# A streaming encoder layer on eight cores: the opening takes v of two blocks first and their heads 0 to 2 by turns

### Which function is being tuned?

```
h = rms_norm(x, norm_in_w) @ w_in              # 1024 -> 5648
u, v, g, z, xbc, dt_raw = split(h)             # 1024 each, xbc 1536, dt 16
vn = layer_norm(v);  mixed = W_mask[head] @ vn (per 128 positions) + bs
a_out = (u * mixed) * silu(g)                  # 8 heads of 128 channels
xbc = silu(causal_conv(xbc, 4 taps))           # 12 groups of 128 channels
y = ssd_scan(xbc, softplus(dt_raw + dt_bias), ...)
b_out = rms_norm((y + D * xs) * silu(z))
out = rms_norm(x + concat(a_out, b_out) @ w_out)
```

### What does the change do?

The steps (m, h) no longer go block by block: heads 0 to 2 of blocks 0 and 1 go by turns, then heads 3 to 7 of block 0, then those of block 1, then the rest as before. All four v tiles of block 1, with the roots, scalings and turnings that they need, stand ahead of the first step. x of block 1 is asked for after the fourth piece of v's weights instead of after the first piece of Wg; the weights of the steps are asked for in the order of their use, behind waits of the prologue only. The stores and loads of x, xT and h of later blocks, the stores of zeros and the building of decay rows move to later steps. The v of block 2 stands in steps 3 to 6 of block 1, its turned load is asked for at step 3 of block 1, and its normalised rows are made at step 0 of block 2. The buffers acc, actb, sg, ug, mx and aTr are counted by the step instead of by the block. Channel groups go in plain order (CO).

```diff
-        CO = [0, 8, 1, 9, 2, 3, 4, 5, 6, 10, 7, 11]
+        CO = list(range(12))
         XS = [[0, 1], [2], [3], [4], [5], [6, 7], [8, 9], [10, 11]]
+        PAIRED = 3
+        STEPS = [(m, h) for h in range(PAIRED) for m in range(2)] + [(m, h) for m in range(2) for h in range(PAIRED, 8)]
+        STEPS += [(m, h) for m in range(2, NB) for h in range(8)]
+        STEP = {mh: s for s, mh in enumerate(STEPS)}
+        CHANS = [(m, p) for m, h in STEPS for p in XS[h]]
+        CHAN = {mp: k for k, mp in enumerate(CHANS)}
+
+        def sums_at(m):
+
+            return 3 if m == 1 else 1
+
...
+        VP = [[R2, R0, R1, R2], [R0, R1, R0, R2], [R2, R2, R2, R2]]
+        TP = [[R2, R0, R1, R2], [R0, R1, R2, R2]]
 
         def vslot(m):
-            return (2, 3, 4, 5) if m == 0 else (1, 2, 3, 4)
-
-        def tiles_to(m):
-
-            return 4 * m
...
-            sp.wait_ge(ld_wg[0], 16)
+            sp.wait_ge(ld_wv[3], 16)
...
             wload(ld_wx[0], Wx, OX, 0)
+            wload(ld_wg[0], Wg, OG, 0)
             pool.wait_ge(wv_ready, 8)
-            for c in range(2):
+            wload(ld_wu[0], Wu, OU, 0)
+            for c in range(1, 4):
+                pool.wait_ge(pe_pro, 2 * c + 3)
+                wload(ld_wx[c], Wx, OX, c)
                 wload(ld_wg[c], Wg, OG, c)
                 wload(ld_wu[c], Wu, OU, c)
-                if c == 1:
-                    pool.wait_ge(pe_pro, 5)
-                wload(ld_wx[4 if c == 0 else 1], Wx, OX, 4 if c == 0 else 1)
+            wload(ld_wx[4], Wx, OX, 4)
+            wload(ld_wx[5], Wx, OX, 5)
 
...
+            def v_tile(M, i):
+                v_wait(M, i)
+                for kk in range(8):
+                    v_step(M, i, kk, kk == 0)
+
+            v_tile(0, 3)
+            pe_turn(4)
+            pe_turn(5)
+            v_tile(1, 0)
+            pe_turn(6)
+            v_tile(1, 1)
+            pe_turn(7)
+            v_tile(1, 2)
+            v_tile(1, 3)
+
+            for s, (m, h) in enumerate(STEPS):
...
+                block(Wx, CO[XS[h][0]], ld_wx[CO[XS[h][0]] // 2], x_full)
+                if h == sums_at(m):
+                    pe_actot(m, wait_ring())
+                if h == turned_at(m):
+                    pe_agT(m, wait_ring())
+                block(Wg, h, ld_wg[h // 2], g_full)
+                block(Wu, h, ld_wu[h // 2], u_full)
+
+                pe.wait_ge(*xh_done(m))
+                if s == 0:
+                    pe.wait_ge(dve_pro, DVE_PRO)
+                pe.wait_ge(mx_ready, s)
+                W = WmT if m < 8 else WmTs
+                for i in range(n):
+                    ins = nc.tensor.matmul(MIX[:, i * 128:(i + 1) * 128], lhsT=xhat[m % 2][:, i, h * 128:(h + 1) * 128], rhs=W[:, h, :],
+                                           start=True, stop=True)
+                mix_full.inc(ins)
+                if len(XS[h]) == 2:
...
+                if m + 1 < NB and h in vslot(m) and vslot(m).index(h) < ntil(m + 1):
+                    v_tile(m + 1, vslot(m).index(h))
...
         def act_project():
-            for i in range(4):
+            for i in range(3):
                 act_v(0, i)
+            act_root(4)
+            act_root(5)
+            act_v(0, 3)
+            act_turned(4)
+            act_turned(5)
+            act_root(6)
             act_cluster(0, None)
+            act_root(7)
+            act_lnd(0)
+            act_v(1, 0)
+            act_turned(6)
+            act_v(1, 1)
+            act_turned(7)
+            act_v(1, 2)
+            act_v(1, 3)
+            act_cluster(1, None)
...
         def dve_project():
-            for i in range(4):
+            for i in range(3):
                 dve_bn(0, i)
+            dve_h(4)
+            dve_h(5)
+            dve_bn(0, 3)
             dve_dt(0)
+            dve_h(6)
...
+            dve_h(7)
+            for i in range(4):
+                dve_bn(1, i)
+            dve_dt(1)
+            dve_ln(1)
+            for s, (m, h) in enumerate(STEPS):
...
+                if m == 2 and h == 0:
+                    for i in range(4):
+                        normed(2, i)
...
+                if 1 <= m and m + 1 < NB and h == (PAIRED if m == 1 else 0):
+                    x_turned(m + 1)
...
+                if s in (3, 4):
+                    x_in(8 + 2 * (s - 3))
+                    x_in(9 + 2 * (s - 3))
+                if m == 0 and h in (3, 5):
+                    x_kept((h - 3) // 2)
+                if s in (8, 9):
```

More of the change, by code:

```diff
@@ L469, in pe_turn @@
                 pe.wait_ge(turn_ready, 1)
+            elif 4 <= t < 7:
+                pe.wait_ge(vs_ready, (2, 3, 4)[t - 4])
+            elif t == 7:
+                pe.wait_ge(turn_ready, 7)
             P = TP[t // 4][t % 4]
@@ L586, in ring_uses @@
         def ring_uses():
[L588 to L598, removed]
+            for s, (m, h) in enumerate(STEPS):
+                for j, p in enumerate(XS[h]):
+                    yield xraw_ready, CHAN[m, p] + 1
+                    if j == 0:
+                        if h == sums_at(m):
+                            yield AG_ready, m + 1
+                        if h == turned_at(m):
+                            yield ag_ready, m + 1
+                        yield sg_ready, s + 1
+                        yield ug_ready, s + 1
         RING = list(ring_uses())
@@ L617, in v_wait @@
                         pe.wait_ge(vs_ready, 1)
-                else:
[L619 to L622, removed]
+                elif M == 1:
+                    pe.wait_ge(turn_ready, (5, 6, 7, 8)[i])
+                    if i == 2:
+                        pe.wait_ge(vs_ready, 5)
+                    pe.wait_ge(dtr_ready, 1)
+                else:
+                    pe.wait_ge(ld_xT[M % 2], 16 * (M // 2))
                     pe.wait_ge(vs_ready, 4 * M + i)
@@ L672, in z_first @@
                     z_full.inc(ins)
[L674 to L714, removed]
@@ new lines, in pe_project @@
+                W = WmT if m < 8 else WmTs
[4 more added lines that the diff above has]
+                if len(XS[h]) == 2:
+                    block(Wx, CO[XS[h][1]], ld_wx[CO[XS[h][1]] // 2], x_full)
+                if m + 1 < NB and h in vslot(m) and vslot(m).index(h) < ntil(m + 1):
+                    v_tile(m + 1, vslot(m).index(h))
@@ L716, in pe_project @@
+                if m == 8:
+                    for zb in ZS[h]:
+                        z_first(zb)
             tp = tailp[:].rearrange("p c k -> p (c k)")
@@ L760, in act_cluster, with act_lnd @@
                 act_rx(rx_of)
+        def act_lnd(M):
+            w = 16 * ntil(M)
             act.wait_ge(dtc_ready, M + 1)
@@ L766, in act_v @@
             act.wait_ge(v_full, 4 * M + i + 1)
-            if M > 0:
+            if M == 1:
+                act.wait_ge(xh0_ready, i + 1)
+            elif M > 1:
                 act.wait_ge(*xh_done(M - 1))
-            vs_ready.inc(nc.scalar.copy(out=VS[:, i, :], in_=VP[min(M, 1)][i][:]))
+            vs_ready.inc(nc.scalar.copy(out=VS[:, i, :], in_=VP[min(M, 2)][i][:]))
         def act_project():
-            for i in range(4):
+            for i in range(3):
                 act_v(0, i)
-            act_cluster(0, None)
+            act_root(4)
[4 more added lines that the diff above has]
+            act_root(6)
+            act_cluster(0, None)
+            act_root(7)
[7 more added lines that the diff above has]
+            act_cluster(1, None)
             act.wait_ge(pe_pro, 1)
             act.wait_ge(dve_pro, DVE_C)
-            for m in range(NB):
+            for s, (m, h) in enumerate(STEPS):
                 T = ntok(m)
@@ L787, in conv_in @@
                     P = x_ring(m, p)[:, 0:T]
-                    nc.scalar.activation(out=acc[:, p % 3, 0:T], in_=P, func=AF.Identity, scale=cwb[:, p, 3:4], bias=cwb[:, p, 4:5])
-                    act.wait_ge(carry_done, 1 if m == 0 else 3 * m + p // 4 - 1)
+                    nc.scalar.activation(out=acc[:, k % 3, 0:T], in_=P, func=AF.Identity, scale=cwb[:, p, 3:4], bias=cwb[:, p, 4:5])
+                    if m == 1 and p < 4:
+                        act.wait_ge(conv_done, CHAN[0, p] + 1)
+                        act.wait_ge(act_own, act_own.inc(nc.scalar.copy(out=raw[:, p, 0:3], in_=raw[:, p, 512:515])))
+                    else:
+                        act.wait_ge(carry_done, 1 if m == 0 else 3 * m + p // 4 - 2)
                     if m == 7:
@@ L800, in conv_out @@
                         return
-                    p, t = k % 12, ntok(k // 12)
+                    t = ntok(CHANS[k][0])
                     act.wait_ge(conv_done, k + 1)
[L803 to L821, removed]
-                    if m == 0 and h == 0:
-                        for i in range(4):
-                            act_squares(1, i)
-                        act_rx(1)
-                    if m == 0 and h in (1, 2):
-                        act_squares(2, 2 * (h - 1))
-                        act_squares(2, 2 * (h - 1) + 1)
```

(213 more changed lines are left out.)

220 lines of the change are left out of this document (32 added, 188 removed).

### Where does the old version spend its time?

The page is one execution under the profiler, slowest core; times in us unless marked ns, Lnnn a source line. Parts: engine busy times, 40 slices in busy tenths (PEclk is TensorE's granted clock), DMA queues, the critical chain, the costliest instruction groups (busy, mean ns, idle before and its releaser), DMA issues.

```text
span 1222.6 us, 23531 instructions; the slowest of 8 cores (1210.9 to 1222.6 us)
## 1 busy us (share of the span) xinstructions
PE 1125.6 (92%) x7008; PEld 572.2 (47%) x7008; DVE 869.9 (71%) x1355; ACT 721.2 (59%) x1268; POOL 444.5 (36%) x352
## 2 busy tenths in 40 slices
PE   4958999999999999999988889999999999999996
PEld 3423444444444444444455444555555555555553
DVE  2464787878878797868785468666666666667884
ACT  5344565647373645536363545777777777777763
POOL 4302321324232331323434344444444444444453
PEclk9979999999999999999998969999999999999999
DMA  9999454445546453524643787666656566555634
GB/s 242 159 192 174 137 138 152 117 151 130 170 106 176 128 145 123 134 92 101 189 89 121 187 251 154 183 147 176 176 146 177 157 184 155 169 155 166 182 122 156
DMA packets 215162, 189.78 MB, mean 155 GB/s; under 512 B 87481, under 2 KB 189453, under 8 KB 212830
## 3 DMA queue, kind: packets, MB, share of 16 engines
q1 hardware_dynamic: 198030, 171.49, 49.6%
q0 software_dynamic: 17008, 16.78, 9.3%
HBM read 114.54 MB, written 70.41 MB: 151 GB/s over the span
## 4 chain that ended last, share of the span: by engine, by line
PE 68%; DVE 9%; ACT 8%; issue 8%; DMA 4%; SPq 1%; DVEq 0%; ACTq 0%; POOL 0%; POOLq 0%
PE R L658 17%; PE MO L1562 10%; PE MO L1571 9%; PE R L1455 8%; DVE acc L969 5%; PE R L629 5%; PE R L630 4%; PE R L1476 3%; PE R L1507 2%; PE R L1521 2%; ACT raw L796 2%; DMA XF<-xp 2%; PE R L1488 2%; PE R L670 1%; ACT actb L804 1%
## 5 line engine op out<-in xcount | busy, mean ns | idle before, releaser
L969 DVE SCALAR_TENSOR_TENSOR acc<-raw,cst,acc 128x512 f32<-128x512 bf16 (+1 forms) x324 | 278.7, 865 | 72.0 <-ACT raw L796 31.2
L1104 POOL TENSOR_TENSOR aTr<-mx,ug 128x512 bf16<-128x512 f32 (+1 forms) x72 | 86.8, 1206 | 317.4 <-DVE mx L1009 317.2
L658 PE MATMUL R<-xT,Wx 128*128 128x512 bf16 (+1 forms) x864 | 194.1, 373 | 8.0 <-ACT raw L796 6.6
L1853 POOL TENSOR_TENSOR XR<-XR,nf_bc 128x1024 f32<-128x1024 f32 x34 | 80.0, 2353 | 271.6 <-ACT XR L1671 271.6
L658 PE MATMUL R<-xT,Wg 128*128 128x512 bf16 (+1 forms) x576 | 130.2, 369 | 10.4 <-DVE ug L1002 7.1
L658 PE MATMUL R<-xT,Wu 128*128 128x512 bf16 (+1 forms) x576 | 129.2, 367 | 10.9 <-DVE ug L1002 10.9
L1562 PE MATMUL MO<-Wo,aT 128*128 128x512 bf16 x544 | 131.4, 385 | 0.2 <-DVE XR L1750 0.2
L788 ACT ACTIVATE acc<-R,cst 128x512 f32<-128x512 f32 (+1 forms) x108 | 81.2, 751 | 78.3 <-PE R L658 74.9
L658 PEld LDWEIGHTS R<-xT,Wx 128*128 128x128 bf16 x864 | 80.8, 99 | 93.8 <-issue 17.0
L1571 PE MATMUL MO<-Wo,bT 128*128 128x512 bf16 x544 | 123.4, 379 | 0.6 <-DVE XR L1743 0.6
L769 ACT COPY VS<-R 128x1024 f32<-128x1024 f32 x34 | 34.2, 1013 | 143.4 <-PE R L630 143.4
(11 more groups left out here) (254 smaller groups left out, 1966.8 us busy)
## 6 DMA issues: line engine op xcount, KB each, us to landing
XF<-xp SPq DMA_DIRECT2D x32, 512.0 KB, 4.9
XR<-xp SPq DMA_DIRECT2D x32, 512.0 KB, 4.2
yp<-XR SPq DMA_DIRECT2D x32, 512.0 KB, 2.8
actd<-actb SPq DMA_DIRECT2D x96, 128.0 KB, 2.1
aT<-atd SPq DMA_DIRECT2D x17, 512.0 KB, 5.1
xtd<-xT SPq DMA_DIRECT2D x8, 1024.0 KB, 7.3
atd<-aTr SPq DMA_DIRECT2D x64, 128.0 KB, 4.1
xT<-xtd SPq DMA_DIRECT2D x8, 1024.0 KB, 5.8
```

The costliest lines, as they stand in the source:

```text
L658: ins = nc.tensor.matmul(P[:, 0:T], lhsT=W[:, kk, c * 128:(c + 1) * 128], rhs=X[:, kk, 0:T], start=(kk == 0), stop=(kk == 7))
L969: ins = nc.vector.scalar_tensor_tensor(out=A, in0=src, scalar=cwb[:, p, k:k + 1], in1=A, op0=ALU.mult, op1=ALU.add)
L1104: aT_ready.inc(nc.gpsimd.tensor_tensor(out=aTr[h % 4][:, 0:T], in0=mx[:, h % 2, 0:T], in1=ug[h % 2][:, 0:T], op=ALU.mult))
L1853: fin_ready.inc(nc.gpsimd.tensor_tensor(out=XR[(t - 2) % 3][:], in0=XR[(t - 2) % 3][:], in1=nf_bc[:], op=ALU.mult))
```

### How long did it take before?

| | |
|---|---|
| time of three runs | 1224.08, 1224.74, 1338.14 us (median 1224.74) |
| profiled execution, slowest core | span 1222.6 us |
| spans of the eight cores | 1210.9 to 1222.6 us |
| busy shares | PE 92%, DVE 71%, ACT 59%, POOL 36% |
| chain that ended last | PE 68%, DVE 9%, ACT 8%, issue 8%, DMA 4% |
| PE busy in 40 slices of 30.6 us | 4958999999999999999988889999999999999996 |

### Did it help?

Change in run time: +0.53%.

The changed kernel took 1231.82 us (median of 5 runs, 1229.74 to 1234.87) against 1226.5 us for the kernel before on the same chip. The ratio is 1.0053, 95% interval 1.0038 to 1.0067: slower by half a per cent, where 1 per cent less was forecast. The profiled execution has a span of 1229.1 us against 1222.6 us; busy times are the same to some 1 us on PE and DVE and within 7 us on ACT, so on balance the difference is idle time of TensorE.

A forecast was written before the change was run, and what follows sets the result against it. The prediction took TensorE as the bound (busy 92% of the span, 68% of the chain that ended last). Some 23 us of opening holes less 11 to 12 us of new waits gave 12 us faster, 1213 us, range 1202 to 1226 us.

The forecast's parts named there:

- The holes of the opening would fill: TensorE's four slices between 60 and 120 us: most of 23 us (18.7 idle, 4.3 low clock) should go.
- 3 us before block 1's first turning: Before block 1's first turning: about 3 us come back, since scaling and turning stand behind the copies of v.
- 3 us before its last: Before block 1's last turning: about 3 us come back, as it waits behind block 0's four normalisations.
- 2 us at v of block 2: Block 2's v: 2 us come back, its 7.5 us turned load being asked for one head (5.2 us of matmuls) ahead.
- 2 us for block 2's normalised rows: Block 2's start: 2 us come back, since its normalised rows are made when its head 0 has begun.
- 1 to 2 us where VectorE is the slower: Between the heads of block 0: 1 to 2 us come back where VectorE, without v there, is slower.
- The way to a slower kernel that the forecast named: Ahead of head 0, VectorE/ScalarE queue holds TensorE, clock falls, heads run at VectorE's pace; 17 us of waits, 1230 us.
- the likeliest case: Whole kernel: 12 us faster, 1213 us; the outcome within 2% was given 0.88.

### Why was the prediction wrong?

**The outcome.** The kernel became slower (1231.82 against 1226.5 us) because about 21 us won in the opening were given back in three single waits of TensorE between 139 and 232 us: 11.8 us for the gating of step 8 (block 0, head 5), 7.5 us for block 2's normalised v, 4.3 us for block 2's transposing load. The main one is the first: VectorE, which does the gating, stood waiting for a row buffer whose store SyncE had asked for too late and behind a 1 MB store. With the stores of the two h rows asked for one step earlier, and nothing else changed, TensorE's wait fell from 11.8 to 1.6 us and the kernel took 1218.97 us, 0.9953 times the kernel before (0.9936 to 0.9971) instead of 1.0053 times.

**The holes of the opening would fill: right.** The forecast took 18.7 us of idle time and 4.3 us of low clock in four slices and expected most of them back. By 139 us the projections were 96 matmuls further, 20.9 us at 1.74 us for eight. One reading in it was wrong: it put all four holes down to the turning of block 1's rows. The fourth, from 110 to 120 us, stood behind the last of these turnings (87.75 us); TensorE waited there 3.13 us for ScalarE's copy of a result and 1.31 us for VectorE. It filled as well.

**Where that gain comes from: the early v, not the turns.** The forecast named both. With the steps put back block by block and v of block 1 kept early, the kernel took 1214.50 and 1215.17 us, beside 1213.76 us with turns, and TensorE never waited for weights; at the mark in block 2 (the start of its dA sums, as the mean of eight cores) the turns are worth 3.0 us at most. Both of these kernels had the waits eased by three moves: the 1 MB store of xT later, GpSimd's tiles of block 2 ahead of the copy, the load of block 2 one step earlier.

**3 us before block 1's first turning: right** (3.15 us). **3 us before its last: did not come**, the turning started without a wait, since VectorE and ScalarE were done in time.

**2 us at v of block 2: too small.** It was worked out as 7.5 us for the load less 5.2 us of matmuls, as if the load were asked for when the head began. SyncE asked for it at 167.96 us, behind the stores of sums and of an activation, some 4 us after the last x matmuls of block 0; the wait was 4.3 us. With the request one step earlier the same mark came 4.8 us sooner.

**2 us for block 2's normalised rows: too small by 5.5 us.** The step counted GpSimd's work but not what it stood behind: a copy of 0.20 us that waited for block 1's last convolution held four tiles of 6.09 us. With the tiles ahead of that copy TensorE's wait fell from 7.5 to 1.7 us and the mark came 7.4 us sooner.

**1 to 2 us where VectorE is the slower: the step that failed.** It was 11.8 us. The forecast looked at VectorE's busy time, and the wait did not come from that: VectorE stood idle for 10.34 us. In step 8 it needs a row buffer whose store SyncE asks for only at the end of its own step 8. Both programs make rows in pairs and store them one step later, and in the kernel before VectorE stood for 6.14 us at the same place:

```profile
125.54 2.48 DVE L944 SCALAR_TENSOR_TENSOR HN<-XF,sA,HN 128x1024 bf16<-128x1024 f32 x2 [6.14 <-DMA hd<-HN]
```

There TensorE still had a v tile of block 1 to make, 16 matmuls of 0.217 us, and a step with such a tile took 9.8 us from one mixing to the next (95.18 to 104.94 us) where a step of the changed kernel takes 5.4 us (122.60 to 128.00 us); the change moved those tiles ahead and left the distance between making and storing, counted in steps, as it was. VectorE now stood for 10.34 us and TensorE for 11.8. That the missing v tiles are what uncovered the wait is read from the two traces and was not tried by itself. That the place of the two row stores in SyncE's program makes it was shown by the move of them alone.

That place costs in two ways. Of the 10.34 us, 3.3 us passed before SyncE asked for the store at all, and 7.0 us until it had landed, since the change had also put the 1 MB store of xT just ahead of it. With that 1 MB store moved away the first row's store landed in 2.5 us, TensorE's wait fell to 7.9 us and the kernel came to 1.0030 times before (1.0017 to 1.0042), 2.8 us less than the changed kernel; the load of block 2 waited 1.4 us longer. A third part was not tried alone: the change also put a 512 KB load of x between the two row stores, and the second row's store landed in 5.5 us even without the 1 MB store. The Trainium skill, page "DMA: Bandwidth & Descriptors", section "Queues, rings and completion order", says that a DMA engine takes descriptors in ring order and that a semaphore's increment lands only after all earlier writes of that engine. By that rule, the trace agrees: the 1 MB store asked for at 135.87 us landed at 142.5 us, and the row's store of 256 KB asked for at 136.34 us only at 143.3 us.

**The way to a slower kernel that the forecast named** was a long queue of roots, statistics and scalings on VectorE and ScalarE that holds TensorE ahead of head 0, and heads that run at VectorE's pace; it gave 1230 us, close to the 1231.82 us measured. That nearness is luck. Ahead of head 0 TensorE waited for block 1's rows and statistics 3.15 and 0.85 us, and between 76 and 139 us it was busy for 60.8 of 63 us; the time went in the three waits.

**The clock.** The waits cost more than their length. The granted clock was 0.71 in the empty slice from 140 to 150 us and 0.78 in the next, and 0.83 from 220 to 240 us. The first eight matmuls after the longest wait took 3.57 us, where eight of the same kind took 1.89 us before it. After the wait for the transposing load the next matmuls start 0.43 to 0.58 us apart and not 0.22, the lower of the two levels, 1.2 GHz. In the chain that ended last:

```profile
167.96 6.97 DMA xT<-hd
174.93 0.35 issue
175.28 0.58 PE R L647
175.86 0.43 PE R L648
176.30 0.44 PE R L647
```

**The sum.** The three waits are 23.6 us on core 5. On the same core a lead of 20.9 us at 139 us had become a lag of 4.85 us at the mark in block 2 (237.66 against 232.81 us): 25.7 us lost between them, the waits and some 2 us of low clock. With those three moves together, though the first only to 7.0 us, the kernel took 1213.76 us, 0.9923 times before, 9 us less, where 12 us less were forecast. So the forecast is about what the change gives with its new waits eased; the likeliest case did not allow for them. The row stores asked for early were not run together with the other two moves.

### What carries over to other kernels?

When work is moved out from between the steps of a pipeline, the steps get shorter, and every distance that is counted in steps (a store one step after its rows are made, a load one step before its use) gets shorter in time: cost each such distance anew, against the request's place in the issuing engine's program and not against the engine's busy share. In an engine that works in program order, look at what stands ahead of the critical operation: here a copy of 0.20 us held four tiles and with them TensorE for 5.8 us, and one store of 1 MB made TensorE's longest wait 3.9 us longer. Judge a lead won early at a mark that stands behind every place where the order was changed.

### What did the runs show of the hardware that was not expected?

The cores of one execution differ by 7 us in how soon they reach the same mark (225.97 to 232.88 us before, with one program on all), so that a mark on one core tells a change of 4 us badly: the transposing load asked for earlier had the mark at 227.1 us on core 2 and at 234.9 us on core 7. The mean over eight cores followed the measured times to 2 us. Against the kernel before it was 6.4 us later in the changed kernel (the ratio says 6.5 us), 10.7 us sooner with the three moves that eased the waits together (9.4 us), 3.8 us sooner with the row stores asked for early (5.8 us).
